# Key block 1 directly behind the first twelve chunks, gate and convolution blocks with stationary weights, five places for pages

### What is the reference?

```python
def project_in(x, l, attn_norm, w_in, q_norm, k_norm):      # one (2048, 5120) projection: q | k | v | u
    z = rms_norm(x, attn_norm[l]) @ w_in[l]
    ...
    return rms_norm(q, q_norm[l]), rms_norm(k, k_norm[l]), v, u
...
    q, k, v, u = project_in(...)                            # prompt 16+256 tokens; 8 sequences x 4 tokens
    # attention: two softmaxes per head, a = p1 - lambda * p2; the decode sequences also attend to
    # 2048 cached keys and values each, gathered through a page table
    # convolution: h = a * sigmoid(g), (a, g) = split(u); depthwise over 31 taps; LayerNorm; SiLU
    x = x + concat(attention, convolution) @ w_out          # (2048, 2048)
    h = rms_norm(x, mlp_norm[l]) @ w_up[l]                  # (2048, 8192)
    x = x + square(relu(h)) @ w_down[l]                     # (8192, 2048)
```

### Which lines change?

Key block 1 now follows the first twelve chunks directly, then u blocks 0, 2, 1, 3. The u blocks use the weights as the stationary side, 128 columns at a time, against 132 moving columns (hi and rest of 66 tokens) for the rounded part and 66 for the rest; the two halves are added by VectorE, and the copies, transposes and two-place row buffer of u are gone. The key pages stand beside the eight chunks of u blocks 0 and 2 and no longer beside key block 1. Pages have five places (two in the ring, and the places that `prod`, `key_t` and the second spare chunk use at other times), three of them from the start. Some value pages are weighed later. The sixteen warm-up matmuls ahead of the first chunk are gone. The diff, cut to its core (U0 and K1 are renamed S1 and S2, the first and second stage; the renaming itself is left out):

```diff
 
 PLAN = [slot for g in range(4) for slot in (("k", 0, g), ("q", 0, g), ("q", 1, g))]
 U_ORDER = (0, 2, 1, 3)
-for _kind, _b in (("u", 0), ("k", 1), ("u", 2), ("u", 1), ("u", 3), ("v", 0), ("v", 1)):
+for _kind, _b in (("k", 1), ("u", 0), ("u", 2), ("u", 1), ("u", 3), ("v", 0), ("v", 1)):
     PLAN += [(_kind, _b, g) for g in range(4)]
 AT = {slot: i for i, slot in enumerate(PLAN)}
 STORED = {"q": 0, "u": 4 * Q_B, "k": 4 * (Q_B + U_B), "v": 4 * (Q_B + U_B + K_B)}
...
     return AT[kind, b, 3] + 1
 
 
-U0, K1, U1, U2, U3, V0, V1 = (AT[_s] for _s in (("u", 0, 0), ("k", 1, 0), ("u", 2, 0), ("u", 1, 0), ("u", 3, 0),
+S1, S2, U1, U2, U3, V0, V1 = (AT[_s] for _s in (("k", 1, 0), ("u", 0, 0), ("u", 2, 0), ("u", 1, 0), ("u", 3, 0),
                                                ("v", 0, 0), ("v", 1, 0)))
-U_BANK = (3, 0, 1, 3)
+U_PAIR = (2, 0, 2, 0)
 O0 = N_IN
...
 def _homes():
 
     free = [(0, s) for s in range(RAW)] + [(V1 + k + 1, RAW + k) for k in range(MORE)]
-    free += [(V0 + 3, RAW + MORE), (U3 + 3, RAW + MORE + 1)]
+    free += [(V0 + 3, RAW + MORE), (V0 + 2, RAW + MORE + 1)]
     once = RAW + MORE + SPARE
...
 PIECES = N_PAGES // 2
 RING = 2
 GRP = 2
-THIRD = PIECES + 2
-
-
-def page_of(i):
-
-    if i == THIRD:
-        return RING, 1
-    return (i - (i > THIRD)) % RING, (i - (i > THIRD)) // RING + 1
+IN_X_RAW_0, IN_X_RAW_1, IN_KEY_T, IN_PROD, IN_SCORE = range(5)
+PAGE_HOME = [IN_X_RAW_0, IN_X_RAW_1, IN_PROD, IN_X_RAW_0, IN_X_RAW_1, IN_PROD, IN_X_RAW_0, IN_X_RAW_1,
+             IN_X_RAW_0, IN_X_RAW_1, IN_KEY_T, IN_X_RAW_0, IN_X_RAW_1, IN_SCORE, IN_X_RAW_0, IN_X_RAW_1]
+THIRD, SCORED = PAGE_HOME.index(IN_KEY_T), PAGE_HOME.index(IN_SCORE)
+
+
+def page_turn(i):
+
+    return sum(PAGE_HOME[j] == PAGE_HOME[i] for j in range(i + 1))
 
 
 def page_free(i):
 
-    return max([j + 1 for j in range(i) if page_of(j)[0] == page_of(i)[0]], default=0)
+    return max([j + 1 for j in range(i) if PAGE_HOME[j] == PAGE_HOME[i]], default=0)
 
 
 SUB = PAGE // GRP
...
 
-        (x_sq, x_sq_next), (u, u_tanh, prod, k_kept), (x2_op, h_op, up_c, relu, sq_relu, x2_g), (v_t, v_nat) = aliased(
+        (x_sq, x_sq_next), (u, u_tanh, prod, k_kept), (_, page_k), (x2_op, h_op, up_c, relu, sq_relu, x2_g), (v_t, v_nat) = aliased(
             [("x_sq", [P, KC, T], F32), ("x_sq_next", [P, KC, T], F32)],
             [("u", [P, 16, NU], F32), ("u_tanh", [P, 8, NU], F32), ("prod", [P, 2, OWN, TAPS], F32),
              ("k_kept", [P, N_H, NU], F32)],
+            [("beside_u", [P, 16, NU], F32), ("page_k", [P, GRP * D_ATTN], F32)],
             [("x2_op", [P, KT, 2, NO], F32R), ("h_op", [P, 2, KC, LO0 + NO], F32R), ("up_c", [2 * NO, 2, BLK], F32),
              ("relu", [P, 2, KC, NO], F32), ("sq_relu", [P, KC, NO], F32), ("x2_g", [P, 4, KC, NO], F32)],
             [("v_t", [P, 4, T], F32), ("v_nat", [P, 3, D_ATTN], F32)])
...
 
-            return page_x[:, :] if i == THIRD else page[:, page_of(i)[0], :]
+            if PAGE_HOME[i] < RING:
+                return page[:, PAGE_HOME[i], :]
+            return {IN_KEY_T: page_x, IN_PROD: page_k, IN_SCORE: spare_1}[PAGE_HOME[i]][:, :]
 
...
                     sp.wait_ge(w_used, FREED[i])
+                if i == IN_SPARE_1:
+                    sp.wait_ge(page_used, SCORED + 1)
                 if i == IN_X2_N:
...
                 g = i % PIECES
-                if i >= RING and i != THIRD:
+                if page_free(i):
                     pool.wait_ge(page_used, page_free(i))
+                if i == SCORED:
+                    pool.wait_ge(w_used, U3 + 3)
                 if i == THIRD:
                     pool.wait_ge(s_mm, 2 * PIECES)
                 pool.indirect_dma_start(out=page_at(i), out_offset=None, in_=src,
                                         in_offset=bass.IndirectOffsetOnAxis(ap=rows[:, g:g + 1], axis=0))\
-                    .then_inc(page_in[page_of(i)[0]], 16)
+                    .then_inc(page_in[PAGE_HOME[i]], 16)
 
             pool.memset(warm[:, :], 1.0).then_inc(warmed, 1)
-            pool.memset(w_hi[:, HI - 1, 0:2 * BLK].bitcast(F32), 0.0).then_inc(blank_ok, 1)
             pool.dma_start(pages[:, :], pages_in).then_inc(pages_ok, 16)
             pool.memset(q_blk[:], 0.0).then_inc(zeroed, 1)
...
             load_piece(0)
-            pool.wait_ge(w_used, U0)
+            pool.wait_ge(w_used, S1)
             load_piece(1)
+            load_piece(2)
             pool.dma_start(cst[:, LATE], cst_in[:, LATE]).then_inc(cst_late, 16)
             pool.wait_ge(cst_late, 16)
             pool.tensor_copy(ext[:, :, PRE + OWN:2 * PRE + OWN], c["state"].rearrange("p (a t) -> p a t", t=PRE))\
                 .then_inc(state_ok, 1)
-            for i in range(RING, PIECES + RING):
+            for i in range(RING + 1, PIECES + RING):
                 load_piece(i)
             pool.wait_ge(k_ok, N_H)
             pool.tensor_copy(k_kept[:], k_t[:, :, 0:NU]).then_inc(k_kept_ok, 1)
...
                 turn = U_ORDER.index(b)
-                if kt == 0:
-                    pe.wait_ge(kv_taken, (4, 5, 6, 8)[turn])
-                cols = slice(BLK * part, BLK * (part + 1))
-                out, hi, lo = acc[0:NU, U_BANK[turn], :], w_hi[:, i % HI, cols], lo_at(i, cols)
-                mm(out, a[:, kt, 0, 0:NU], hi, start=kt == 0, stop=False)
-                mm(out, a[:, kt, 1, 0:NU], hi, start=False, stop=False)
-                return mm(out, a[:, kt, 0, 0:NU], lo, start=False, stop=kt == KT - 1)
+                pair = U_PAIR[turn]
+                for m in range(4):
+                    if kt == 0 and turn >= 2:
+                        pe.wait_ge(u_taken, (1, 3)[turn - 2] + m // 2)
+                    elif kt == 0:
+                        pe.wait_ge(kv_taken, (7, 5)[turn] + m // 2)
+                    cols = slice(BLK * part + P * m, BLK * part + P * (m + 1))
+                    bank, first = acc[:, pair + m // 2], 2 * NU * (m % 2)
+                    mm(bank[:, first:first + 2 * NU].rearrange("p (s t) -> p s t", s=2), w_hi[:, i % HI, cols],
+                       a[:, kt, :, 0:NU], start=kt == 0 and m % 2 == 0, stop=False)
+                    end = mm(bank[:, first:first + NU], lo_at(i, cols), a[:, kt, 0, 0:NU], start=False,
+                             stop=kt == KT - 1 and m % 2 == 1)
+                return end
 
             def query(i, part):
 
...
-                    pe.wait_ge(att_v, 3)
                 for m in range(4):
                     cols = slice(P * m, P * (m + 1))
-                    if b < Q_B:
-                        last = mm(aux[:, 3, NO * m:NO * (m + 1)], z_row[0:2 * NO, b % 2, cols], c["eyes"][0:2 * NO],
-                                  start=True, stop=True)
-                    else:
-                        last = transpose(aux[:, 3, NU * m:NU * (m + 1)], z_row[0:NU, b % 2, cols], eye[0:NU, 0:NU])
+                    last = mm(aux[:, 3, NO * m:NO * (m + 1)], z_row[0:2 * NO, b, cols], c["eyes"][0:2 * NO],
+                              start=True, stop=True)
                 last.then_inc(z_turned, 1)
 
             def wide(i, part):
...
-                        pe.wait_ge(*((z_copied, 3) if m == 3 else (kv_taken, m + 1)))
+                        pe.wait_ge(kv_taken, m + 1)
                     if kt == 0 and kind == "v" and b == 0:
-                        pe.wait_ge(*((z_copied, 4), (z_copied, 5), (kv_taken, 7), (z_copied, 6))[m])
+                        pe.wait_ge(u_taken, (7, 8, 5, 6)[m])
                     if kt == 0 and kind == "v" and b == 1:
...
             def weigh_piece(g):
-                buffer, turn = page_of(PIECES + g)
-                pe.wait_ge(page_in[buffer], 16 * turn)
+                pe.wait_ge(page_in[PAGE_HOME[PIECES + g]], 16 * page_turn(PIECES + g))
                 if g == 0:
                     pe.wait_ge(att_a, 2)
...
 
-            pe.wait_ge(blank_ok, 1)
-            pe.wait_ge(x_in[0], 16)
-            blank = w_hi[:, HI - 1, :]
-            for n in range(WARM):
-                width = (132, BLK)[n % 2]
-                last = mm(acc[:, 3, 0:width], blank[:, 0:P], blank[:, BLK:BLK + width], start=True, stop=True)
-            last.then_inc(blank_used, 1)
             pe.wait_ge(cst_ok, 16)
-            for i in range(U0):
+            for i in range(S1):
                 for part in range(KC):
                     project_in(i, part)
...
+                project_in(S1 + 3, part)
 
             for g in range(PIECES):
-                i = K1 + g
+                i = S2 + g
+                if g == 0:
+                    turn_keys(0)
                 project_in(i, 0)
                 project_in(i, 1)
-                if g == 0:
-                    turn_narrow(2)
-                turn_keys(2 * g)
                 if g:
+                    turn_keys(2 * g)
                     score_keys(2 * g - 1)
                 if g in (5, 6):
                     sum_keys(1, 2 * (g - 5))
...
                     if i == U2 and part == 0:
                         score_keys(2 * PIECES - 1)
```

(130 more changed lines are left out.)

### Where does the old version spend its time?

One profiled execution on the slowest core, in us unless ns is written; L12 is line 12 of the kernel. 1 busy time (PEld: TensorE's weight loads), 2 busy tenths in 40 slices (PEclk: granted clock), 3 DMA queues, 4 the chain that ended last, 5 costly groups with the idle time before them and its releaser, 6 DMA issues.

```text
span 666.5 us, 8954 instructions; the slowest of 8 cores (658.2 to 666.5 us)
## 1 busy us (share of the span) xinstructions
PE 537.8 (81%) x3100; PEld 364.1 (55%) x3100; DVE 508.1 (76%) x409; ACT 425.7 (64%) x362; POOL 27.9 (4%) x33
## 2 busy tenths in 40 slices
PE   3998999989998999896889888766767666766676
PEld 2876698656576985454554554433434433433443
DVE  2789554557979558998798998777777777787778
ACT  5777732568432368787777777666666666666665
POOL 1001110111210000000000000000000000000000
PEclk9899999999999999999999999999999999999999
DMA  8999998889999999999999999999999999999992
GB/s 242 333 345 336 343 323 276 259 259 325 332 339 338 302 316 328 341 342 341 344 339 337 337 346 340 340 336 341 345 339 335 343 338 342 337 344 338 336 336 82
DMA packets 33821, 214.83 MB, mean 322 GB/s; under 512 B 3516, under 2 KB 3772, under 8 KB 9292
## 3 DMA queue, kind: packets, MB, share of 16 engines
q1 hardware_dynamic: 31056, 195.80, 87.3%
q0 software_dynamic: 2720, 18.44, 8.7%
HBM read 213.00 MB, written 1.23 MB: 321 GB/s over the span
## 4 chain that ended last, share of the span: by engine, by line
DMA 36%; PE 34%; SPq 10%; DVE 9%; issue 6%; ACT 5%; DVEq 0%; POOL 0%; ACTq 0%; POOLq 0%
DMA raw<-w_all 12%; DMA more<-w_all 10%; SPq L352 10%; DMA spare<-w_all 5%; DVE w_lo L1242 5%; DMA page<-cache_v,rows 4%; ACT w_hi L981 4%; DMA page<-cache_k,rows 4%; PE acc L497 4%; PE aux L896 3%; PE acc L499 3%; PE acc L498 3%; PE aux L897 3%; DVE more_lo L1242 2%; PE acc L919 2%
## 5 line engine op out<-in xcount | busy, mean ns | idle before, releaser
L1242 DVE TENSOR_TENSOR w_lo<-raw,w_hi 128x2048 fp32r<-128x2048 f32 x120 | 273.7, 2289 | 66.2 <-ACT w_hi L981 65.8
L981 ACT CAST w_hi<-raw 128x2048 fp32r<-128x2048 f32 x120 | 227.9, 1904 | 100.1 <-DMA raw<-w_all 53.9
L896 PE MATMUL aux<-w_hi,x_op 128*72 128x512 f32 x256 | 102.6, 401 | 36.2 <-DVE w_lo L1242 18.3
L919 PE MATMUL acc<-w_hi,h_op 128*100 128x512 f32 x248 | 71.4, 410 | 55.2 <-DVE w_lo L1242 24.9
L1242 DVE TENSOR_TENSOR more_lo<-more,w_hi 128x2048 fp32r<-128x2048 f32 x40 | 91.6, 2290 | 23.2 <-ACT w_hi L981 23.1
L981 ACT CAST w_hi<-more 128x2048 fp32r<-128x2048 f32 x40 | 76.2, 1904 | 36.7 <-DMA more<-w_all 24.7
L919 PEld LDWEIGHTS acc<-w_hi,h_op 128*100 128x100 f32 x248 | 36.6, 166 | 89.5 <-issue 80.6
L497 PE MATMUL acc<-a,w_hi 128*128 128x276 f32 x256 | 77.9, 304 | 8.5 <-DVE w_lo L1242 8.5
L896 PEld LDWEIGHTS aux<-w_hi,x_op 128*72 128x72 f32 x256 | 36.1, 141 | 75.2 <-issue 57.6
L498 PE MATMUL acc<-a,w_hi 128*128 128x276 f32 x256 | 75.2, 294 | 0.0
L499 PE MATMUL acc<-a,w_lo 128*128 128x276 f32 x240 | 70.7, 295 | 0.0
(11 more groups left out here) (237 smaller groups left out, 674.0 us busy)
## 6 DMA issues: line engine op xcount, KB each, us to landing
raw<-w_all SPq DMA_DIRECT2D x121, 1024.0 KB, 20.4
more<-w_all SPq DMA_DIRECT2D x40, 1024.0 KB, 31.8
spare<-w_all SPq DMA_DIRECT2D x21, 1024.0 KB, 31.0
x_raw<-x_t SPq DMA_DIRECT2D x4, 552.0 KB, 17.4
once<-w_all SPq DMA_DIRECT2D x1, 1024.0 KB, 12.2
raw<-w_all SPq DMA_DIRECT2D x4, 256.0 KB, 26.1
cst<-constants POOLq DMA_DIRECT2D x1, 420.0 KB, 17.1
ext_out<-ext POOLq DMA_DIRECT2D x1, 384.0 KB, 13.9
```

The costliest lines, as they stand in the source:

```text
L896: mm(aux[0:2 * NO, b % 2, :], op, w_hi[:, i % HI, cols], start=kt == 0, stop=False)
L919: last = mm(acc[0:LO0 + NO, nb, :], op, w[:, BLK * nb:BLK * (nb + 1)], start=b + j == 0 and first, stop=False)
L981: copy(w_hi[:, i % HI, :], raw_at(i)).then_inc(hi_ok, 1)
L1242: v.tensor_tensor(lo_at(i), raw_at(i), w_hi[:, i % HI, :].bitcast(F32), ALU.subtract).then_inc(lo_ok, 1)
```

### How long did it take before?

| what | value |
|---|---|
| time, median of 3 runs | 675.52 us (673.99 to 676.5) |
| the profiled execution's own time | 668.04 us |
| its span, slowest core | 666.5 us (cores: 658.2 to 666.5) |
| busy: TensorE / weight loads / VectorE / ScalarE | 537.8 / 364.1 / 508.1 / 425.7 us |
| DMA | 214.83 MB, mean 322 GB/s |
| DMA in the 40 slices of the span, GB/s | 325 to 345 in most; 323, 276, 259, 259 in slices 6 to 9 (83 to 150 us) |
| mean granted TensorE clock, by core | 0.980 to 0.994 |

### Faster or slower?

The kernel now needs 5.3% more time.

The changed kernel takes 722.19 us (median of four, 707.76 to 727.25) against 674.75 us for the kernel before: a ratio of 1.053, with a 95% interval of 1.042 to 1.064. The ratio is smaller than that of the two medians because in three of five executions (721.8 to 727.3 us) cores of one die stood at a lower clock and every ratio here, with the mean behind it, leaves such executions out; the other two took 707.8 and 711.2 us. By the ratio the change costs some 36 us. The forecast was 676.5 us, between 665 and 689. The profile is that of the execution of 707.8 us.

What follows compares the result with a forecast made beforehand. TensorE's order of work, not memory, was taken to set the time from the second key block to the end of the value blocks; 12.1 - 1.0 - 10.0, about 1 us more, gave 676.5 us, between 665 and 689.

Steps and rivals of the forecast that it cites:

- the added weight loads: U blocks: 512 short matmuls, each with 128 columns of stationary weights, instead of 192 long ones, 12.1 us more.
- price of the new matmuls: U blocks: 512 short matmuls at 0.11 us each, the pace of transposing probabilities, 56.3 us against 44.2 us before.
- the forecast of no change: Whole kernel: about 1 us more, 676.5 us; chance 0.27 for a time within 0.5%.
- the transposes of u: U blocks: four transposes of 0.25 us each are removed, 1.0 us less.
- The page waits: TensorE's waits for pages: at best all removed, 5.5 us for values and 4.5 us for keys.
- one for one: Output chunks on: a shift of the end of the value blocks reaches the kernel's end nearly in full.
- The removed warm-up: Ahead of the first chunk: the warm-up ends before that chunk is ready, so it carries no term.
- The named way to a slower time: U blocks: short matmuls keep the wide ones' 0.123 us, 63 us for 512, kernel about 683 us; slower by over 0.5%: 0.37.

### Why was the prediction wrong?

**The main cause: TensorE's clock.** Turning the u blocks' matmuls around, so that each streams 132 or 66 columns between loads of 128 columns of weights, lets the granted clock fall to 0.5, the 1.2 GHz level, in the middle of continuous work. On the slowest core it was there from 95 to about 122 us and from 166.5 to 228 us, 88 us in all, whose work takes 44 us at the full clock. Streaming 248 and 124 columns instead, with the same loads at the same pace, took the long fall away on every core and brought the loss from 5.3% of the time before (some 36 us) to 2.0% (some 14 us): more than half of it, by columns whose results nobody reads. The rest is not this long fall. Short falls stayed, a faster TensorE met a wait of 4.8 us for VectorE that had been 0.7 us, and the added weight loads had nothing to set against them (below).

The prediction's step that failed is its price of the new matmuls, 56.3 us for 512 of them at 0.11 us: it took the pace from a row at the full clock and used it for the whole stage, with no term for the clock. The row was right while the clock lasted, 0.11 us a matmul; at 0.5 a pair took 0.43 us instead of 0.225, and the falls, which held the value blocks' start too, cost 31 to 44 us by core. The profile before showed the clock at 1.00 nearly throughout, but with 276 or 512 columns streamed in the projection's matmuls, and I did not ask what the change would do to that. So the forecast of no change, and the 689 us at its upper end, left out the one thing that then happened.

**The added weight loads: right in size.** Forecast were 12.1 us for 512 short matmuls instead of 192 long ones, less 1.0 for the transposes of u. With the wide columns TensorE took 189.6 us from the start of the thirteenth chunk to the output chunks on a core whose clock was mostly full, against 172.3 us with the u blocks' weights turned back into the moving side and all else kept: 17.3 us more, of which 4.7 us is the longer way from the last u matmul to the value blocks (that wait for VectorE) and 12.6 us the work up to there. In time the two kernels differ by 10.6 us, 688.0 and 677.5 us in the mean. The Trainium skill, "TensorE: Matmul & The Clock Gate", section "Back-to-back issue gap", says that the spacing in such a stream is set by the weight load and the matmul together; the trace agrees that the columns alone do not set it, with 0.22 to 0.23 us a pair at 132 and 66 columns and at 248 and 124 alike.

**The page waits: gone, without a gain.** The prediction took off up to 10 us for waits on gathered pages, on the ground that a shift of the end of the value blocks reaches the end of the kernel one for one. The 10 us were the slowest core's; the other seven had 3.4 to 7.6 us. The waits did go, to none in the changed kernel. But with the u blocks' weights turned back and the new order, five page places and key tiles beside u blocks kept, 1.6 to 1.9 us of page wait were left on six cores, and the kernel took 677.7 us, 1.0046 of the time before (0.997 to 1.012). So this term failed as well, and why is only in part known. One for one held for the later end: the output chunks came 42 us later on the slowest core, whose span grew by 40. For an earlier end it held less: turning the u blocks back from the wide columns brought the output chunks 19.6 us forward and the spans only 14.4 us (mean of six cores on one chip). That fits a DMA near its rate, 313 to 320 GB/s up to 240 us on these cores and 335 to 337 behind 300 us, but no run set the DMA free, and the kernel before was not traced on that chip.

**The removed warm-up: no term, as forecast.** Without it the first chunks ran at a granted clock of 1.00 (before, six of the eight cores had some us at 0.50 between 13 and 22 us), and the thirteenth chunk began at 62.8 us on the slowest core, against 63.2 us before.

**The named way to a slower time did not happen.** It was that the short matmuls keep the wide ones' pace of 0.123 us a matmul, for 683 us; the pace at the full clock was 0.11. The orientation of the u blocks alone, put into the kernel before with its old order and page places, cost 7.1% (6.8 to 7.3), more than the whole change's 5.3%: the new order is not what makes it slow.

### What carries over to other kernels?

When a change swaps the stationary and the moving side of a matmul, price it twice: by the weight loads, and by the granted clock that the new stream keeps, which a busy share of 100% does not vouch for. Look at the clock row of every stretch first; if it halves without a wait ahead, widening the moving side where the loads set the pace (248 columns cost what 132 did here) shows at once whether the few columns are the cause. Do not book a wait that TensorE loses in full: here its going brought no gain, and 19.6 us of an earlier end were worth 14.4.

### What did the runs show of the hardware that was not expected?

- The clock fell to 0.5 with TensorE busy 10.00 of 10 us and no wait ahead: in the changed kernel from 157 to 170 us on, on all eight cores. On five cores it came back only in the value blocks' 276-column matmuls (on core 7 at 227.9 us, 3.6 us after they began); on cores 2, 3 and 5 it was also back at 1.00 for some 3 us near 200 us, from about the end of 16 matmuls of 256 columns that weigh a value page, and fell again among the u matmuls. The Trainium skill, "TensorE: Matmul & The Clock Gate", section "What's actually happening", describes a monitor that halves the clock by how busy the engine has been and gives idleness as the condition. The trace agrees on the two levels of these falls; that the engine has to be idle in the profile's sense it does not bear out, and here the measurement decides.
- The length of a fall differs from core to core in one execution of the same program: the first one lasted some 7 us on core 2 and 27 us on core 7, with spans of 694 and 706 us.
- Short falls also follow short waits: 1.9 us ahead of one, 4.8 us ahead of another, in the kernel whose u blocks stream 248 and 124 columns. On two of its cores the first did not come.
- With the u blocks' weights turned back into the moving side, cores 0 and 1 were granted 0.81 from 56 to 216 us, while cores 2 and 3 stayed at 0.99 on average.
